# HGRN heads of a hybrid decoder: the query product ahead of the weight split, and the sample state products on two row blocks

### What does this kernel compute?

```python
q, f_logit, i, z = jnp.split(x @ w_in, 4, axis=-1)          # (tokens, 2048) @ (2048, 8192)
f = lb + (1.0 - lb) * jax.nn.sigmoid(f_logit)
k = (1.0 - lb) * jax.nn.sigmoid(-f_logit)
q = jax.nn.silu(q) * HGRN_DK ** -0.5
...
# per head: o = sum over s <= t of (q_t * decay * k_s) v_s + (q * exp(G)) S
S = exp(G_last) * S + einsum('bhsd,bhse->bhde', k * exp(G_last - G), v)   # state of each sequence
o = o * rsqrt(mean(o * o) + NORM_EPS) * norm_w
out = (o * silu(z)) @ w_o
```

### What does the change do?

On DVE, `first_q` moves ahead of `split_lo(n + 3)` in every head. The sample tokens' keys and values are transposed twice, into partitions 0 to 31 and 32 to 63, by plain fp32 products with the identity in place of one transpose. The mask table puts the first four sequences on the first 32 partitions and the other four on the second, so `Vm` has half the columns on twice the partitions, and the two state products read different blocks of 32 rows. They are issued together, behind k-step 9 of the dense tile, where they stood behind k-steps 8 and 10.

```diff
-        Vm = sb("Vm", [SMP, NB, P])
+        Vm = sb("Vm", [2 * SMP, NB // 2, P])
...
             def v_by_token(e):
...
-                pe.transpose(sm_ps[0:SMP, 0:P], v[:, SEQ:T], k.ident[:, :]).then_inc(s.vt_mm, 1)
+                for h in range(2):
+                    mm = pe.matmul(sm_ps[SMP * h:SMP * h + SMP, 0:P], v[:, SEQ:T], k.ident[:, :], start=True, stop=True)
+                mm.then_inc(s.vt_mm, 1)
             def k_by_token(e):
...
-                pe.transpose(sm_ps[0:SMP, 0:P], K[:, SEQ:T], k.ident[:, :]).then_inc(s.kt_mm, 1)
+                for h in range(2):
+                    mm = pe.matmul(sm_ps[SMP * h:SMP * h + SMP, 0:P], K[:, SEQ:T], k.ident[:, :], start=True, stop=True)
+                mm.then_inc(s.kt_mm, 1)
...
-            def sample_state(e, hb):
+            def sample_state(e):
                 pe.wait_ge(s.vm, e + 1)
-                if hb == 0:
-                    pe.wait_ge(s.a_ev, 7 * e + 7)
-                else:
-                    pe.wait_ge(s.S, 4 * e + 4)
-                out = (lev_ps[1], tok_ps)[hb]
-                pe.matmul(out[:, :], ktok[0:SMP, 4, :], Vm[:, 4 * hb:4 * hb + 4, :].rearrange("p b v -> p (b v)"),
-                          start=True, stop=True).then_inc(s.sn_mm, 1)
+                pe.wait_ge(s.a_ev, 7 * e + 7)
+                pe.wait_ge(s.S, 4 * e + 4)
+                for h, out in enumerate((lev_ps[1], tok_ps)):
+                    r = slice(SMP * h, SMP * h + SMP)
+                    pe.matmul(out[:, :], ktok[r, 4, :], Vm[r, :, :].rearrange("p b v -> p (b v)"),
+                              start=True, stop=True).then_inc(s.sn_mm, 1)
...
-                    dense(n, dict(zip((1, 2, 3, 4, 5, 6, 8, 10, 13), late(e - 1))))
+                    dense(n, dict(zip((1, 2, 3, 4, 5, 6, 9, 13), late(e - 1))))
...
-                act.copy(vtok[0:SMP, 4, :], sm_ps[0:SMP, 0:P]).then_inc(s.vtok, 1)
+                act.copy(vtok[0:2 * SMP, 4, :], sm_ps[0:2 * SMP, 0:P]).then_inc(s.vtok, 1)
...
-                act.copy(ktok[0:SMP, 4, :], sm_ps[0:SMP, 0:P]).then_inc(s.ktok, 1)
+                act.copy(ktok[0:2 * SMP, 4, :], sm_ps[0:2 * SMP, 0:P]).then_inc(s.ktok, 1)
...
-                pool.tensor_tensor(Vm[:, :, :], vtok[0:SMP, 4:5, :].broadcast_to([SMP, NB, P]),
-                                   k.h_seq[0:SMP, :].unsqueeze(2).broadcast_to([SMP, NB, P]), ALU.mult).then_inc(s.vm, 1)
+                pool.tensor_tensor(Vm[:, :, :], vtok[0:2 * SMP, 4:5, :].broadcast_to([2 * SMP, NB // 2, P]),
+                                   k.h_seq[0:2 * SMP, :].unsqueeze(2).broadcast_to([2 * SMP, NB // 2, P]), ALU.mult
+                                   ).then_inc(s.vm, 1)
...
                     scaled_out(n + 1, qr)
-                    split_lo(n + 3)
                 else:
...
                     gate(0)
-                    split_lo(n + 3)
                 first_q(e)
+                split_lo(n + 3)
                 take(e, 0)
```

More of the change, by code:

```diff
@@ L1368, in late @@
                         lambda: sample_out(e, 1), lambda: sample_out(e, 2), lambda: sample_out(e, 3),
-                        lambda: sample_state(e, 0), lambda: sample_state(e, 1), lambda: norm(e)]
+                        lambda: sample_state(e), lambda: norm(e)]
             two_dense(0, 0, {})
@@ L1394, in _ @@
             two_dense(H1, 2 * KT, {5: last[0], 6: last[1], 7: lambda: sample_outs(2), 8: lambda: sample_outs(4),
-                                   9: last[6], 10: last[7], 13: last[8]})
+                                   9: last[6], 13: last[7]})
             for g in range(H1 + 2, NT - 1):
@@ L1872, in constants @@
         t[f"h_lev{m}"] = four(level_t(i32, 1, m))
-    t["h_seq"] = pad((u[:, None] // DS == np.arange(NB)[None, :]) * 1.0)
+    of_seq = (u[:, None] // DS == np.arange(NB)[None, :]) * 1.0
+    t["h_seq"] = pad(np.concatenate([of_seq[:, 0:NB // 2], of_seq[:, NB // 2:]]))
     return t
```

### What does the profiler show before the change?

The page is one execution under the profiler, slowest core; times in us unless marked ns, Lnnn a source line. Parts: engine busy times, 40 slices in busy tenths (PEclk is TensorE's granted clock), DMA queues, the critical chain, the costliest instruction groups (busy, mean ns, idle before and its releaser), DMA issues. The chain is left out here.

```text
span 3002.3 us, 81200 instructions
## 1 busy us (share of the span) xinstructions
PE 2810.9 (94%) x37008; PEld 2640.4 (88%) x37008; DVE 1332.6 (44%) x2185; ACT 1127.8 (38%) x1560; POOL 120.4 (4%) x91
## 2 busy tenths in 40 slices
PE   5999999999979999999789899999999999999995
PEld 4899999999967888888689889999999999998995
DVE  4434323332127777777532353344443444334223
ACT  5444423332234555555332343332333333333221
POOL 0000000000000000001000000000000000000000
PEclk8999999999989999999889999999999999999998
DMA  3233333333311122221152232222222232222322
GB/s 120 91 109 107 111 108 120 108 111 107 117 57 54 59 58 59 62 62 55 41 204 85 86 131 93 72 94 86 86 72 93 76 104 73 86 91 68 115 85 96
DMA packets 81925, 271.17 MB, mean 90 GB/s; under 512 B 16176, under 2 KB 22064, under 8 KB 61104
## 3 DMA queue, kind: packets, MB, share of 16 engines
q1 hardware_dynamic: 72368, 248.15, 24.7%
q10 hardware_dynamic: 9216, 17.83, 1.6%
HBM read 220.51 MB, written 45.42 MB: 89 GB/s over the span
## 5 line engine op out<-in xcount | busy, mean ns | idle before, releaser
L114 PE MATMUL t_pair<-t_x_hi,t_w_hi 128*128 128x272 f32 x3072 | 676.1, 302 | 41.3 <-DVE t_x_lo L1631 31.4
L114 PE MATMUL t_pair<-t_x_hi,t_w_lo 128*128 128x272 f32 x3072 | 639.5, 290 | 0.0
L114 PE MATMUL t_pair<-t_x_lo,t_w_hi 128*128 128x272 f32 x3072 | 639.2, 290 | 0.0
L114 PEld LDWEIGHTS t_pair<-t_x_hi,t_w_hi 128*128 128x128 f32 x3072 | 484.6, 191 | 79.0 <-issue 51.0
L114 PEld LDWEIGHTS t_pair<-t_x_lo,t_w_hi 128*128 128x128 f32 x3072 | 487.2, 190 | 0.0
L114 PEld LDWEIGHTS t_pair<-t_x_hi,t_w_lo 128*128 128x128 f32 x3072 | 485.1, 191 | 0.0
L114 PE MATMUL ab_pair<-ab_x_hi,ab_w_hi 128*128 128x272 f32 x2048 | 432.9, 293 | 23.8 <-ACT ab_x_hi L283 19.0
L114 PE MATMUL ab_pair<-ab_x_hi,ab_w_lo 128*128 128x272 f32 x2048 | 425.8, 290 | 0.0
L114 PE MATMUL ab_pair<-ab_x_lo,ab_w_hi 128*128 128x272 f32 x2048 | 424.3, 289 | 0.0
L326 DVE TENSOR_TENSOR ab_w_lo<-ab_raw,ab_w_hi 128x2048 fp32r<-128x2048 f32 x64 | 146.6, 2292 | 524.6 <-ACT ab_w_hi L258 524.6
L114 PEld LDWEIGHTS ab_pair<-ab_x_hi,ab_w_hi 128*128 128x128 f32 x2048 | 325.8, 190 | 29.4 <-issue 21.0
(11 more groups left out here) (332 smaller groups left out, 3647.7 us busy)
## 6 DMA issues: line engine op xcount, KB each, us to landing
ab_raw<-in_w_in SPq DMA_DIRECT2D x64, 1024.0 KB, 4.9
t_raw<-in_hgrn_in SPq DMA_DIRECT2D x64, 1024.0 KB, 4.9
t_raw<-in_rwkv_wo SPq DMA_DIRECT2D x16, 1024.0 KB, 4.9
t_raw<-in_hgrn_wo SPq DMA_DIRECT2D x16, 1024.0 KB, 4.9
t_Ss<-in_hgrn_s SPq DMA_DIRECT2D x16, 512.0 KB, 4.3
out_hgrn_s<-t_Sd SPq DMA_DIRECT2D x16, 512.0 KB, 6.6
ab_nxt<-in_x SPq DMA_DIRECT2D x4, 1088.0 KB, 9.2
scr_r<-ab_stage ACTq DMA_DIRECT2D x16, 272.0 KB, 2.1
```

What stands on the lines that cost most here:

```text
L114: mm = pe.matmul(out[:, a, 0:TH], w, x[:, kt, a * TH:(a + 1) * TH], start=(kt == 0 and n == 0), stop=(kt == KT - 1 and n == 2))
```

### How fast was the old version?

| what | before |
|---|---|
| median of 3 runs | 3004.26 us (3002.2 to 3005.49) |
| profiled execution, its time | 3004.13 us |
| profiled execution, span | 3002.3 us |
| TensorE matmul busy | 2810.9 us, 94% |
| DVE busy | 1332.6 us, 44% |
| ScalarE busy | 1127.8 us, 38% |
| GpSimd busy | 120.4 us, 4% |
| granted TensorE clock, mean | 0.978 |
| HGRN heads, first level product to the last head's | from 1772 to 2748 us of the span |

### What happened to the run time?

The kernel now needs 0.92% less time.

| what | before | after |
|---|---|---|
| median, 6 runs of each | 3004.88 us (3000.31 to 3007.69) | 2977.38 us (2973.29 to 2979.52) |
| ratio to before | | 0.9908, 95% interval 0.9895 to 0.9920 |
| profiled execution, its time | 3004.13 us | 2976.09 us |
| profiled execution, span | 3002.3 us | 2974.3 us |
| a steady head, from one head's level 0 to the next head's | 63.63 us | 62.05 us |

What follows compares the result with a forecast made beforehand. TensorE was taken to bound the heads' stretch. Reorder 18.6 us plus state products 10.9 less doubled transposes 7.0 made 22.5 us gained, about 2982 us; predicted 2981 us, between 2970 and 2992.

Steps and rivals of the forecast that it cites:

- TensorE bounds the heads: Heads' stretch, 1530 to 2780 us: TensorE waits for little beside the Q product, 20.3 us in 16 waits.
- The move costs DVE nothing: DVE, each head: Q is ready almost 3 us before level 1 wants it; the split still ends at 2345.10.
- The first head gives part of it back at level 2: First head: of its 3.2 us wait, 1.7 us return because the split still holds level 2; reorder gain 18.6 us.
- The passes of the two state products stay in order: State products: only the first's second pass overlaps the second's first; gain 0.68 us a head, 10.9 us in all.
- Full overlap: State products: the other end, where the overlap gives 17.9 us; with full overlap everywhere the kernel is near 2971 us.
- Two products issued together cost as before, less the overlap: State products in each head: the pair takes 1.12 + 0.44 us in place of 2.24.
- A doubled transpose costs two more passes of 0.11 us: 32 transposes: each one-pass transpose becomes two overlapping two-pass products, 0.22 us more each, 7.0 us in all.
- The sum: Whole kernel: 18.6 + 10.9 - 7.0 = 22.5 us gained, so about 2982 us.
- without any overlap: Whole kernel: the case where nothing overlaps, given as about 2993 us.
- its slow end: Neither pair overlaps, transposes cost 10.6 us, level 2 waits longer than level 1 did: about 3012 us; slower had chance 0.04.

### Why was the prediction right, and where three of its terms were wrong?

The kernel became 27.5 us faster mainly because TensorE no longer stands before level 1 (the first small products of a head that need Q): with the query product ahead of the weight split as the only change, the kernel took 2984.3 us against 3004.8, 20.6 us less. The two row blocks with their doubled transposes brought 0.38 us a head, 4.8 us in a run of their own. The forecast was 2981 us; measured 2977.4.

- **TensorE bounds the heads, and the wait for the query product is lost time there.** Right. Before, 20.3 us in 16 waits; after, one wait of 1.5 us, for another product. The forecast's wider stretch, 1530 to 2780 us, also holds 15.2 us of waits for the low part of the activations, which it passed over: 9.5 us ahead of the first head's level 0 and 5.7 behind the last's. A steady head became shorter by 1.22 us with the reorder alone, a little more than the listed wait of 1.14 us. That wait counts from the modelled end of the dense products ahead, 0.41 us behind their start; without a wait level 1 starts 0.34 us behind their start (2268.10 to 2268.44 after), with it 1.55 us (2344.24 to 2345.79 before), 1.21 us later.
- **The move costs DVE nothing, because DVE waited there for the rounded weights.** Right: Q is now made inside that wait, and the split still starts when the rounded weights are there: DVE still waits 1.08 us for them, where it waited 2.53.
- **The first head gives part of it back at level 2.** The wait was right, forecast at 1.7 us, measured 1.51: there level 2 follows two steps of the dense tile behind level 1, and the multiplication that it needs stands behind the split. The price was not. By the forecast the first head gains 3.2 - 1.7 = 1.5 us; with the reorder alone it became 3.20 us shorter (65.65 to 62.45 us). Behind the wait of 3.2 us the granted clock had also fallen to 0.50, which is worth some 1.7 us by an estimate from the rows in the last section; behind 1.5 us it did not fall. So the reorder brought 16 x 1.22 us and 1.98 more in the first head, 21.5 us where 18.6 were forecast.
- **The passes of the two state products stay in order, so only one pass of two overlaps: 0.68 us a head.** This step failed. On two row blocks both first passes start within 0.01 us of each other, and the pair takes 1.06 us, as long as one product (1.05). Full overlap was named as the other end (17.9 us in all) and not taken; measured it is worth 0.85 us a head, 13.6 in all. The Trainium skill, page "TensorE: Matmul & The Clock Gate", section "Part 3: Packing small matmuls — row/col tiling", says that products on different row groups start some 4 ns apart and that products start in program order. The trace agrees on the start (0.01 us, the finest step that it shows), and shows that with two-pass fp32 products the second product's first pass (2306.66 us) goes ahead of the first one's second (2307.18 us).
- **Two products issued together cost as before, less the overlap.** Not priced: one break of the dense stream fewer is worth 0.39 us a head, shown by issuing both together on the same rows (62.41 us a head with the reorder alone, 62.02 with this). The overlap's 0.85 us is the way from that kernel to one with two row blocks and one transpose of 64 columns (61.17). The state products' whole gain is thus 0.39 + 0.85 = 1.24 us a head, 19.8 us over 16 heads where 10.9 were forecast.
- **A doubled transpose costs two more passes of 0.11 us.** Half of what was measured: 0.44 us at each of 32 places, 14.1 us, where 0.22 and 7.0 were forecast. With one transpose of 64 columns in place of the two products a head took 61.17 us, against 62.05. The two products overlap in full (a single plain product of 64 columns costs the same, 62.09 us a head). The cost is one more pass and the gaps of 0.17 and 0.20 us in the weight loads around a plain narrow product, which a transpose of the same columns does not have. I priced passes and not the gaps.

The sum came out near in part by luck, because the errors have opposite signs: 2.9 us too little gained by the reorder and 8.9 by the state products, 7.1 us too little paid. Set side by side, 1.22 + 1.24 - 0.88 = 1.58 us, the steady head's gain; these terms lead from one kernel to the next and must add up. The check that is free of this is the run with the row blocks alone: 1.24 - 0.88 makes 0.36 us a head, and it measured 0.38. From the first head's level 0 to the last's, fourteen steady heads at 1.58 us and the first at 3.56 (65.65 us to 62.09) make 25.7 us, where the trace has 25.6. Two sums beside the forecast do not come out of its own terms: without any overlap 18.6 - 10.6 leaves about 2996 us, where it says 2993, and its slow end is at least 3015 us, where it says 3012. The forecast uses neither.

So the overlap on two row blocks (0.85 us a head) is just paid for by laying keys and values out twice (0.88 us): with both products issued together on the old 32 rows and single transposes the kernel took 2976.2 us, no slower than the change. With two row blocks and one transpose of 64 columns it took 2965.8 us, but that kernel had prompt tokens in one of the blocks. Whether the right tokens can be brought into both blocks at that price, with transposes in place of plain products, was not tried.

### What carries over to other kernels?

When an engine runs its list in order, look for a short operation that stands behind a long one which is itself waiting: moving it into that wait is free, and the wait of the bounding engine that it ends is the gain. Price a change of layout with everything that makes the layout; here an overlap worth 0.85 us was bought for 0.88 us, and most of what was left came from issuing two products together. In a dense stream on TensorE count the breaks as well as the columns: a small plain product put between dense ones costs the gaps on either side of it (0.17 to 0.20 us each here), and two such products in one place share them.

### What did the runs show of the hardware that was not expected?

**A narrow transpose and a narrow plain product are not alike.** A transpose into 32 or 64 columns ran with its weights loaded ahead and no gap; a plain fp32 product of the same shape took two passes and left the weight path idle for 0.17 to 0.20 us on either side, with one block of 64 columns as with two of 32. Why only the plain product has the gaps was not tried.

**The long wait of the first head cost more than itself.** Stretches of the kernel before (us, busy time of TensorE, of its weight loads, DVE, ScalarE and GpSimd, granted clock, DMA share, GB/s):

```profile
1770.00:1773.20 3.20, 0.00 (x0) 0.00 (x0) 2.97 (x3) 0.19 (x1) 0.00 (x0) 1.00 0.01 3
1773.20:1774.50 1.30, 1.29 (x39) 1.25 (x40) 0.99 (x5) 0.00 (x0) 0.00 (x0) 0.81 0.68 101
1774.50:1776.00 1.50, 1.50 (x8) 1.50 (x8) 0.69 (x4) 0.00 (x0) 0.00 (x0) 0.50 0.94 382
1776.00:1778.00 2.00, 2.00 (x42) 1.69 (x42) 0.84 (x3) 0.00 (x0) 0.00 (x0) 0.65 0.41 172
```

and of the kernel after, its wait of 1.51 us and what follows:

```profile
1774.00:1775.60 1.60, 0.15 (x2) 0.00 (x0) 1.60 (x6) 0.00 (x0) 0.00 (x0) 1.00 0.00 0
1775.60:1778.00 2.40, 2.34 (x49) 2.33 (x50) 1.90 (x8) 0.00 (x0) 0.65 (x1) 1.00 0.95 307
```

Behind 3.2 us of standing the granted clock fell to 0.50, the lower of its two levels (1.2 of 2.4 GHz), for a few us, and came back; behind 1.5 us it stayed at 1.00. Weighted by the granted clock, the three stretches behind the wait lose 1.3 x 0.19 + 1.5 x 0.50 + 2.0 x 0.35 = 1.7 us against full speed, an estimate. With the reorder alone the first head's listed wait fell by 1.7 us (3.23 to 1.51) and the head by 3.20, so 1.5 us lie beyond the wait. From 1768 to 1785 us the mean granted clock was 0.90 in the two traces with the wait of 3.2 us (before, and the row blocks alone) and 1.00 in the five with a wait of 1.5 us.

The length of the wait alone does not decide it. In the last head the trace before has a wait of 1.42 us behind the second state product, and then a granted clock of 0.50 (2781 to 2783 us); with the reorder alone the wait at the same place is 1.41 us, and the clock stays at 1.00 (2760.3 to 2766 us). What else decides it stays open.
